# Two decoder layers on one core: the last slots of two projections run by token half, and the norms behind them with it

### What is the reference?

```python
D_MODEL, SEQ, DEPTH, D_FF = 2048, 256, 2, 4 * 2048

def rms_norm(x, gain):
    y = x * rsqrt(mean(x * x, axis=-1) + 1e-6)
    return y * gain

for i in range(DEPTH):
    h = rms_norm(x, norm_mix_pre[i])
    z = h @ w_in[i]                        # 2048 -> 6400 (layer 1 has 32 columns more)
    y_r = rwkv7_mix(token_shift(z[:, :3328]), ...)     # 16 heads of 64, a scan over the tokens
    y_a = moba_attention(rope(q), rope(k), v)          # 8 heads of 128, causal
    y = concat(y_r, y_a) @ w_out[i]        # out-projection, 2048 -> 2048
    x = x + rms_norm(y, norm_mix_post[i])
    h = rms_norm(x, norm_mlp_pre[i])
    m = square(relu(h @ w_up[i])) @ w_down[i]          # 2048 -> 8192 -> 2048
    x = x + rms_norm(m, norm_mlp_post[i])
```

### Which lines change?

- The last four slots of each out-projection (slots 28 to 31: kt 8 to 15 of block 3) run for u = 0 first, all 24 matmuls, and then for u = 1. In the last block of the last quarter of each down-projection kt 8 to 15 do the same. No matmul is added.
- The tail of the norm is split by half (`y_total`, `y_root`, `y_inverse`, `x_update` take u). The tail of u = 0 is put ahead of that of u = 1 on ACT and DVE, with its four `x_update`s. `x_new` counts half by half.
- The root, reciprocal and diagonal matrix in front of an in-projection are by half too (`x_total`, `x_root`, `x_inverse`), and at m = 2 the squares of half 0 come ahead of the tail of half 1, but `hi` of one slot stands between them and that tail.
- PE turns half 0 of pairs 0 to 5 (0 to 3 for m = 1 and 3) first and then half 1. At m = 0 pairs 6 and 7 are turned amid the ticks, as they were elsewhere.
- `hi` and `lo` of the slots behind the boundary move: a slot of 28 to 31 now counts as used in the pass of half 1, and DVE does `lo(k+1)` and `lo(k+2)` (at m = 2 `lo(k)` too) between the tiles of `hT`.
- x is loaded in 8 pieces of 256 KB, half 0 first, in place of 4 of 512 KB, and stored half by half.
- The first key norms of a layer stand behind kt 8 of the group ahead of the mixer, on ACT and DVE at the matching place.

```diff
-            for nb in range(NB):
-                sp.dma_start(xt[:, :, block_cols(nb)],
-                             x[0].rearrange("(u p) f -> p u f", p=P)[:, :, block_cols(nb)]).then_inc(x_in[nb], 16)
+            for u in range(2):
+                for nb in range(NB):
+                    sp.dma_start(xt[:, u, block_cols(nb)],
+                                 x[0, P * u:P * u + P, block_cols(nb)]).then_inc(x_in[u][nb], 16)
...
+                early = 4 if m % 2 else 6
+                for p in range(early):
+                    turn_half(m, p, 0)
+                for p in range(6):
+                    if p >= early:
+                        turn_half(m, p, 0)
+                    turn_half(m, p, 1)
                 for kt in range(KT):
                     pe.wait_ge(h_lo, KT * m + kt + 1)
                     tick(k + kt // SK, 0, kt % SK, hT, kt, b0, kt == 0, kt == KT - 1)
-                    if m and kt in (2, 4):
-                        turn_pair(m, 6 + kt // 4)
+                    if kt in (2, 4):
+                        for u in range(2):
+                            turn_half(m, 6 + kt // 4, u)
...
-                group(k + 4, 0, t, hT, 2)
+                def first_key_norms():
+                    if l:
+                        pe.wait_ge(e["pair_done"], PAIRS + 1)
+                    key_norms(PAIRS * l)
+                group(k + 4, 0, t, hT, 2, {8: first_key_norms})
...
+                for u in range(2):
+                    for s in range(28, 32):
+                        for j in range(2):
+                            half_tick(k + s, 0, j, u, OUT_SLOTS[s][1 + j], 2, False, s == 31 and j == 1)
...
+                            for u in range(2):
+                                for kt in range(whole, KT):
+                                    step(u, kt)
...
                     for u in range(2):
                         act.wait_ge(*((slot_used, k + OUT_END[nb] + 1) if u else (y_half, 20 * l + nb + 1)))
                         y_square(2 * l, nb, u, bank[2 * (nb % 2) + u][:, :])
-                y_root(2 * l)
+                        if nb == NB - 1:
+                            y_root(2 * l, u)
+                            if u == 0:
+                                for j in range(32, 32 + LEAD):
+                                    hi(k + j)
...
                                 act.wait_ge(y_out, 40 * l + 8 + qq * 8 + 2 * nb + u + 1)
                                 y_square(2 * l + 1, nb, u, yt[:, u, block_cols(nb)])
+                                if nb == NB - 1 and u == 0:
+                                    y_root(2 * l + 1, 0)
+                                    hi(k + 64, qq * 16)
+                                    if l < DEPTH - 1:
+                                        for b in range(NB):
+                                            x_square(2 * l + 2, 0, b)
+                                    hi(k + 65, qq * 16)
...
+                    for nb in range(NB):
+                        x_update(m - 1, 1, nb)
+                    x_total(m, 1, 8)
+                    x_inverse(m, 1)
+                    lo(k)
+                    tiles(0, 4)
+                    lo(k + 1)
+                    tiles(4, 10)
+                    lo(k + 2)
+                    tiles(10, 14)
+                    lo(k + LEAD)
+                    tiles(14, KT)
                     lo(k + LEAD + 1)
                 else:
-                    x_update(m - 1, 0)
-                    x_update(m - 1, 1)
+                    x_update(m - 1, 1, 0)
+                    x_update(m - 1, 1, 1)
                     tiles(0, 4)
-                    x_update(m - 1, 2)
+                    x_update(m - 1, 1, 2)
+                    lo(k + 1)
                     tiles(4, 8)
-                    x_update(m - 1, 3)
+                    x_update(m - 1, 1, 3)
+                    lo(k + 2)
                     tiles(8, 14)
...
+                lo(k + 4 + LEAD)
+                key_shift(l, 0, PAIRS * l, 0)
+                key_shift(l, 0, PAIRS * l, 1)
+                key_square(l, 0, PAIRS * l)
+                lo(k + 5 + LEAD)
...
+                        if nb == NB - 1:
+                            y_inverse(2 * l, u)
+                            if u == 0:
+                                for b in range(NB):
+                                    x_update(2 * l, 0, b)
+                                lo(k + 32)
```

More of the change, by code:

```diff
@@ L568, in turn_pair @@
                 for q in range(2):
[L569 to L576, removed]
-            def first_group(m, k, b0):
-                for p in range(6 if m else 8):
-                    turn_pair(m, p)
+                    j = 2 * p + q
+                    to, block = turn_bank(m, p)[:, SEQ * q + P * u:SEQ * q + P * u + P], xt[:, u, P * j:P * j + P]
+                    if m % 2:
+                        a = turned(to, block, ident)
+                    else:
+                        a = mm(to, block, sh[:, 0, P * u:P * u + P], start=True, stop=True)
+                if u:
+                    a.then_inc(h_turned, 1)
+            def first_group(m, k, b0):
+                early = 4 if m % 2 else 6
[5 more added lines that the diff above has]
+                    turn_half(m, p, 1)
                 for kt in range(KT):
@@ L921, in tiles @@
                         f(hT[:, kt, 0, :], turned_tile(m, kt), ACT.Copy, scale=gain(kt)).then_inc(h_hi, 1)
[L922 to L925, removed]
-                    for nb in range(NB):
[L927 to L935, removed]
+                if m == 0:
+                    for u in range(2):
+                        for nb in range(NB):
+                            x_square(m, u, nb)
+                        x_root(m, u)
+                    act.wait_ge(gain_ready, 1)
+                    for j, (a, b) in enumerate(((0, 4), (4, 10), (10, KT))):
+                        tiles(a, b)
+                        hi(j)
+                    hi(k + LEAD)
+                    hi(k + LEAD + 1)
+                elif m % 2 == 0:
+                    for nb in range(NB):
+                        x_square(m, 1, nb)
+                    x_root(m, 1)
+                    hi(k + 2)
+                    tiles(0, 12)
                     hi(k + LEAD)
-                    if m:
-                        tiles(12, KT)
+                    tiles(12, KT)
                     hi(k + LEAD + 1)
@@ L947, in x_norm @@
                     hi(k + LEAD + 1)
[L948 to L955, removed]
+                    for nb in range(2, 4):
+                        for u in range(2):
+                            x_square(m, u, nb)
+                    for u in range(2):
+                        x_root(m, u)
             def gain(l, which):
@@ L1094, in _ @@
                 for nb in range(NB):
[L1095 removed]
+                    for j in range(9 if nb == 0 else OUT_END[nb - 1] + LEAD + 1, min(OUT_END[nb] + LEAD + 1, 32)):
                         hi(k + j)
@@ L1127, in last_block @@
                         def last_block(nb):
-                            for j in range(8):
+                            for j in range(8 if nb < NB - 1 else 5):
                                 hi(k + 32 + 8 * nb + j + LEAD, qq * 16)
@@ L1232, in x_norm @@
                     lo(k + LEAD + 1)
-                    inverse()
+                    for u in range(2):
+                        x_total(m, u, 8)
+                    for u in range(2):
+                        x_inverse(m, u)
             def x_scale(m):
```

203 lines of the change are left out of this document (112 added, 91 removed).

### What did one profiled run look like?

How to read it: one execution, slowest core, us unless ns; L and a number is a source line. 1 busy time by engine, 2 the same in 40 slices (tenths; PEclk the granted TensorE clock), 3 DMA queues, 4 the chain that set the end, 5 groups by cost and what they waited for, 6 DMA issues and landing times.

```text
span 2533.2 us, 48052 instructions
## 1 busy us (share of the span) xinstructions
PE 2473.1 (98%) x16155; PEld 2089.8 (82%) x16155; DVE 1666.8 (66%) x2761; ACT 1234.1 (49%) x1944; POOL 144.6 (6%) x185
## 2 busy tenths in 40 slices
PE   7999999999999999999899999999999999999998
PEld 6888888778888888888788888888788888888886
DVE  4877787666556556566557777876675565664665
ACT  5555555454444344344455556554544453443443
POOL 3101010000000000000011111200000000000000
PEclk9999999999999999999999999999999999999999
DMA  6444344556555565555534444445555555555554
GB/s 196 130 126 126 110 137 127 182 159 199 196 183 185 200 189 186 195 185 190 179 103 133 121 118 126 129 125 186 160 191 202 188 179 199 188 189 192 183 192 148
DMA packets 437897, 419.96 MB, mean 166 GB/s; under 512 B 19502, under 2 KB 351936, under 8 KB 437824
## 3 DMA queue, kind: packets, MB, share of 16 engines
q1 hardware_dynamic: 434176, 412.49, 51.2%
q0 software_dynamic: 3648, 6.52, 0.9%
HBM read 416.84 MB, written 2.10 MB: 165 GB/s over the span
## 4 chain that ended last, share of the span: by engine, by line
PE 95%; ACT 2%; DVE 2%; issue 1%; DMA 0%; SPq 0%; DVEq 0%; ACTq 0%
PE gemm_bank L524 32%; PE gemm_bank L525 17%; PE gemm_bank L549 11%; PE gemm_bank L551 11%; PE gemm_bank L550 11%; PE gemm_bank L527 2%; PE mix_banks L697 1%; PE mix_banks L704 1%; PE mix_banks L749 1%; ACT L1028 1%; PE mix_banks L741 1%; PE mix_banks L668 1%; PE mix_banks L575 1%; ACT b_sm L1025 0%; DVE b_xt L1175 0%
## 5 line engine op out<-in xcount | busy, mean ns | idle before, releaser
L1155 DVE TENSOR_TENSOR b_wlo<-b_raw,b_whi 128x1024 fp32r<-128x1024 f32 x777 | 942.4, 1223 | 524.7 <-ACT b_whi L887 523.4
L524 PE MATMUL gemm_bank<-b_hT,b_whi 128*128 128x512 f32 x3420 | 1246.3, 405 | 2.2 <-DVE b_zt L1161 2.2
L887 ACT ACTIVATE b_whi<-b_raw 128x1024 fp32r<-128x1024 f32 x777 | 810.3, 1057 | 609.7 <-PE gemm_bank L551 424.4
L525 PE MATMUL gemm_bank<-b_hT,b_wlo 128*128 128x256 f32 x3648 | 1011.5, 281 | 0.0
L524 PEld LDWEIGHTS gemm_bank<-b_hT,b_whi 128*128 128x128 f32 x3420 | 643.0, 188 | 153.2 <-issue 7.5
L525 PEld LDWEIGHTS gemm_bank<-b_hT,b_wlo 128*128 128x128 f32 x3648 | 689.4, 189 | 9.5
L549 PE MATMUL gemm_bank<-b_whi,b_mT 128*128 128x512 f32 x1280 | 501.3, 392 | 0.0
L551 PE MATMUL gemm_bank<-b_whi,b_mT 128*128 128x512 f32 x1280 | 498.3, 389 | 0.0
L550 PE MATMUL gemm_bank<-b_wlo,b_mT 128*128 128x512 f32 x1280 | 498.2, 389 | 0.0
L551 PEld LDWEIGHTS gemm_bank<-b_whi,b_mT 128*128 128x128 f32 x1280 | 240.2, 188 | 50.2
L549 PEld LDWEIGHTS gemm_bank<-b_whi,b_mT 128*128 128x128 f32 x1280 | 240.3, 188 | 49.0
(11 more groups left out here) (233 smaller groups left out, 1848.5 us busy)
## 6 DMA issues: line engine op xcount, KB each, us to landing
b_raw<-in_w_up SPq DMA_DIRECT2D x256, 512.0 KB
b_raw<-in_w_down SPq DMA_DIRECT2D x256, 512.0 KB
b_raw<-in_w_in SPq DMA_DIRECT2D x384, 256.0 KB
b_raw<-in_w_out SPq DMA_DIRECT2D x60, 512.0 KB
b_raw<-in_w_in SPq DMA_DIRECT2D x8, 512.0 KB
b_xt<-in_x SPq DMA_DIRECT2D x4, 512.0 KB, 6.0
b_raw<-in_w_out SPq DMA_DIRECT2D x8, 256.0 KB
out<-b_xt SPq DMA_DIRECT2D x8, 256.0 KB, 2.3
```

The lines of the kernel that those rows point to most:

```text
L524: mm(bank[b0 + b][:, :], whi[r][:, cols], pair, start=first, stop=False)
L525: m = mm(bank[b0 + b][:, 0:SEQ], wlo[r][:, cols], act[:, kt, 0, :], start=False, stop=False)
L887: f(whi[r][:, :], raw[r][:, :, :].rearrange("p a b -> p (a b)"), ACT.Copy).then_inc(hi_done, 1)
L1155: tt(wlo[r][:, :], flat(raw[r][:, :, :]), whi[r][:, :].bitcast(F32), ALU.subtract).then_inc(lo_done, 1)
```

### How long did it take before?

| | us |
|---|---|
| three executions | 2535.17, 2534.02, 2534.86; median 2534.86 |
| the profiled execution | 2534.89, its span 2533.2 |
| granted TensorE clock over the span | 0.994 |
| TensorE busy | 2473.1 (98%) |
| VectorE, ScalarE, GpSimd busy | 1666.8, 1234.1, 144.6 |
| DMA | 419.96 MB, mean 166 GB/s |

### Faster or slower?

The edit saved 0.56% of the run time.

The changed kernel took 2519.95 us (median of 4 runs, 2519.64 to 2520.76), the kernel before 2535.02 beside it: ratio 0.9944, 95% interval [0.9932, 0.9955]. The profiled execution took 2519.64 with a span of 2517.6, so 15.6 us of span went, against 16.3 predicted.

A forecast was written before the change was run, and what follows sets the result against it. TensorE, busy 98% of the span, was taken as the bound, so only its gaps could shrink. Terms 1.6 + 2.6 + 6.7 + 2.65 + 0.4 + 2.3 = 16.3 us off 2534.9 gave 2518.6, range 2515.5 to 2521.5.

The forecast's parts named there:

- A and C: Passages from out- to up-projection in layer 0 (A) and layer 1 (C): claimed gains 1.6 and 2.6 us.
- B: Passage between the layers: half 0's turning covers half 1's tail; claimed gain 6.7 us, bounds 4 to 7.7.
- The half pass and the cover: Before E: half 0's four updates, 0.67 us each, are covered by half 1's pass; half 0's pass doesn't stall.
- E: End of the last matmul's 0.23 us before a gap; times in us are counted from it.
- Ticks at 0.50: Sign in the new trace that the prediction is wrong: ticks running at granted clock 0.50.
- the clock rival: The clock falls in A and C all the same, costing 1.6 us each: 2521.8 us; chance 0.16.
- The wait for pair 6: In A and C's first group: pair 6, due at E + 9.1, waits 0.6 us for the update of block 3.
- ACT's `hi` ahead of half 1's square: In B: `hi` of one slot (1.06 us) delays half 1's sum of squares by 0.75 us.
- End, start, key norms: Last updates, kernel start, and each layer's first key norms: claimed gains 2.65, 0.4 and 2.3 us.
- DVE as the bound: Rival: DVE's `lo`s between tiles cost 1.5 us each in A and C, 2.5 in B: 2524.1 us; chance 0.17.

The follow-up runs named there:

- e1: The changed kernel with the half passes alone undone, so slots 28 to 31 run token half by token half within each k-tile: 2538.1 us, ratio 1.0017.
- e3: The changed kernel with 26 unused identity transposes in each of A and C to keep TensorE active: 2516.93 us, ratio 0.9936.
- e6: The changed kernel with DVE's order in A and C changed: half 1's updates of blocks 0 to 2 ahead of the first four tiles: 2511.64 us, ratio 0.9911.
- e8: The changed kernel with e6's and e4's orders, unused transposes in A, B, C and start, and B's last `hi` behind half 1's square: 2510.31 us, ratio 0.9905.
- e9: The changed kernel with the orders of e4 and e6, and in B `hi` of the last slot behind both roots: 2509.17 us, ratio 0.9906.
- e2: The changed kernel with the key norms' move alone undone, so they stand behind the group again: 2522.04 us, ratio 0.9954.
- e11: e9 with x loaded in 4 pieces of 512 KB in place of 8 of 256 KB: 2508.9 us, ratio 0.9906.
- e0: The changed kernel itself, unchanged, run again as a control beside other experiments: ratio 0.9946, span 2518.7.
- e4: The changed kernel with pairs 6 and 7 turned ahead of the ticks again, at the start alone: 2517.38 us, ratio 0.9937.
- e10: e9 with 20 and 12 unused identity transposes added in B: 2509.16 us, ratio 0.9907.

### Why was the prediction right, and where it was not?

The predicted time, 2518.6, is 1.4 us under the 2519.95 measured. It is partly right by luck, by two errors that cancel: A and C brought 2.0 less than predicted, B 1.4 more.

- *The half pass and the cover.* Right: no gap between the passes, half 0's updates at E - 3.66 (predicted E - 3.7), last update at the end done at E + 5.3. e1 shows that the change stands on it: without it 18 us come back, more than was gained.
- *A and C.* The mechanism was right to the tenth up to the first tick (E + 7.05 predicted, 7.06 and 7.13 measured, 6.9 to 7.5 in the other traces). The step that failed is "and at the fast clock": I argued that gaps of at most 2.4 us would keep it up. They were 1.55 and 2.19, and it fell, so the end of the turning and the first two and a half ticks (544.0 to 547.5) ran at 1.2 GHz. Ticks at 0.50 were my own sign of being wrong, and it came, though for 3.4 us and not for a group. That was the clock rival, to which I gave 0.16; its price of 1.6 each was near: 1.0 in the table, 1.2 by e3. (I also had misread where the clock fell in A before: 542.56 is 0.2 us into the turning, not 0.4.) The wait for pair 6 that I had foreseen (0.6) was hidden by the slow ticks; with the clock up in e3 it is 0.19.
- *B.* The term was mis-sized: 8.1 for 6.7. The cover and the overlap were right (half 1 turned at E + 8.3, predicted 8.6; group 13.0, predicted 13.0). The clock was back at E + 7.4 and not E + 10.3, so all of half 1's turning ran fast. I had carried over the 6.3 us of dense work that it took in the kernel before. How much hangs on when the slow spell comes, e6 and e8 show: 25.75 and 23.97. With e6's B the gain is 6.4, so the 8.1 is in part luck too.
- *ACT's `hi` ahead of half 1's square.* I priced it at 0.75; its removal in e9 brought 0.5 at the end of the group.
- *End, start, key norms.* 2.65, 0.4 and 2.3 predicted; 2.7, 0.6 and 2.3 measured, the last confirmed by e2 (2.1). The start's 0.6 is not told from nothing. The page of the Trainium skill, "DMA: Bandwidth & Descriptors" ("Rules for kernel authors"), would have had the smaller pieces of x cost; e11, between 256 and 512 KB, shows no cost.
- *DVE as the bound*, to which I gave 0.17, did not come. I counted DVE's work right for B, 13 us against 13 of ticks, and in A and C e6 shows that it fits even when the ticks start 2.5 us sooner. That the update of block 2 stood behind four tiles, which I listed and costed, was worth 3.9 us each in A and C. I never asked whether it had to.

### What carries over to other kernels?

Split the tail of a projection by half only together with a last part that runs half by half: the split tail without that cover was slower than no split (e1). The other half alone, a split pass with the tail left whole, was not run. Where TensorE waits on a chain of small steps on another engine, look in that engine's own idle for a place for the step that TensorE needs next; 0.67 us moved into a 0.74 us gap bought 3.9 us, some 1.2 of it because the clock stayed up. Price a slow clock by which work it falls on, not by how long it is.

### What did the runs show of the hardware?

- In eight passages of four traces (A and C of the changed kernel, e0, e2 and e4) TensorE had gaps of 1.55 and 2.19 us, and the granted clock fell in all eight. In the eight with the one gap of 1.55 (e6, e9, e10, e11) it fell in none.
- Where it fell varied, from E + 4.8, in the second gap, to E + 7.3, behind the first tick, and so did how long it stayed at 1.2 GHz: 3.4 us in six passages, 6.8 in two. The group was done at 20.6 to 20.7 after the short ones, 21.6 and 21.9 after the long ones, and 19.5 to 19.6 where it did not fall (e3). So one passage of the same code can differ by 1.3 us between two traces. The Trainium skill, "TensorE: Matmul & The Clock Gate" ("What's actually happening"), has idleness bring the throttled state back; the rows agree that gaps went before, and add that the price falls on the dense work behind them.
- At the start 16 turning matmuls took 3.6 to 3.8 us, the slow clock's duration, while the granted clock's column reads 1.00, save in e8, where it reads 0.50. The packed trace of the changed kernel has its first record of the clock at 15.0 us, where these matmuls go from 0.21 to 0.11 us each, and in e8 at 8.4, where the transposes do. So a 1.00 ahead of the first record is not a measurement; durations tell the clock there.
